# Feed-forward products with high and low activation side by side, joined at eviction

## The diff under test

`UH` and `UL` become two halves of one tile, and `HH` and `HL` too. In the feed-forward, except in `opening`, the high weights multiply both halves in one product of 512 columns into a whole PSUM bank; the low weights still multiply the high half alone, into the first 256 columns. VectorE adds the two halves of the bank with a reduction as it evicts. The gate tiles are scaled by `RSTD` in a further operation; the other half is not scaled any more, and `RSTD` is applied to the output tiles instead.

```diff
-        UH, UL = sb("UH", [P, DK, T], FR), sb("UL", [P, DK, T], FR)
+        UHL = sb("UHL", [P, 2, DK, T], FR)
+        UH, UL = UHL[:, 0], UHL[:, 1]
...
-        HH, HL = overlay("HH", [P, FK, T], 0), overlay("HL", [P, FK, T], FK * T)
+        HHL = overlay("HHL", [P, 2, FK, T], 0)
+        HH, HL = HHL[:, 0], HHL[:, 1]
...
+            def onto_both(n, a, both, start=False, stop=False):
+
+                return nc.tensor.matmul(bank(n).rearrange("p (h t) -> p h t", h=2), a, both, start=start, stop=stop)
...
-                        for i, (a, b) in enumerate(((wh, UH), (wl, UH), (wh, UL))):
-                            for k in range(DK):
-                                last = nc.tensor.matmul(bank(n, 0, T), a[:, k, side * P:(side + 1) * P], b[:, k, :],
-                                                        start=i == 0 and k == 0, stop=i == 2 and k == DK - 1)
+                        cols = slice(side * P, (side + 1) * P)
+                        onto_both(n, wh[:, 0, cols], UHL[:, :, 0, :], start=True)
+                        for k in range(DK):
+                            nc.tensor.matmul(bank(n, 0, T), wl[:, k, cols], UH[:, k, :], start=False, stop=False)
+                        for k in range(1, DK):
+                            last = onto_both(n, wh[:, k, cols], UHL[:, :, k, :], stop=k == DK - 1)
...
-                                for a, b in ((wh, HH), (wl, HH), (wh, HL)):
-                                    last = nc.tensor.matmul(bank(n + side, 0, T), a[:, k, side * P:(side + 1) * P], b[:, k0 + k, :],
-                                                            start=k0 + k == 0 and a is wh and b is HH, stop=k0 + k == FK - 1 and b is HL)
+                                cols = slice(side * P, (side + 1) * P)
+                                if k0 + k == 0:
+                                    onto_both(n + side, wh[:, k, cols], HHL[:, :, 0, :], start=True)
+                                last = nc.tensor.matmul(bank(n + side, 0, T), wl[:, k, cols], HH[:, k0 + k, :], start=False, stop=False)
+                                if k0 + k:
+                                    last = onto_both(n + side, wh[:, k, cols], HHL[:, :, k0 + k, :], stop=k0 + k == FK - 1)
...
+            def halves_sum(dst, n):
+
+                return v_.reduce_sum(dst, bank(n).rearrange("p (h t) -> p t h", h=2), AX.X)
+
+            def add_halves_to_x(name, m):
+                n = first[name] + m
+                part = TMP[:, m % 2, 0:T]
+                wait_product(dve, n)
+                link(halves_sum(part, n))
+                link(v_.tensor_tensor(part, part, RSTD[:], ALU.mult))
+                v_.scalar_tensor_tensor(X[:, m, :], part, 0.5, X[:, m, :], ALU.mult, ALU.add).then_inc(evicted[n % BANKS], 1)
+                wait_evicted(dve, n)
+                add_squares(m)
...
+                def joined(dst, n):
+
+                    wait_product(dve, n)
+                    halves_sum(dst, n).then_inc(evicted[n % BANKS], 1)
...
-                    for side in range(2):
-                        scaled(SILU[:, side, :], n + side)
+                    if j == 0:
+                        for side in range(2):
+                            scaled(SILU[:, side, :], n + side)
+                    else:
+                        for side in range(2):
+                            wait_product(dve, n + side)
+                            link(halves_sum(SILU[:, side, :], n + side))
+                        for side in range(2):
+                            v_.tensor_tensor(SILU[:, side, :], SILU[:, side, :], RSTD[:], ALU.mult).then_inc(evicted[(n + side) % BANKS], 1)
...
-                    scaled(TMP[:, 0, 0:T], n)
+                    joined(TMP[:, 0, 0:T], n)
                     feed.to(s0 + 2 * j + 3)
-                    scaled(TMP[:, 1, 0:T], n + 1)
+                    joined(TMP[:, 1, 0:T], n + 1)
...
-                        add_to_x(name + ".out", 0.5, m)
+                        add_halves_to_x(name + ".out", m)
```

## The computation

```python
def swiglu(x, w_in, w_out):
    a, b = jnp.split(x @ w_in, 2, axis=-1)
    return (jax.nn.silu(a) * b) @ w_out
...
    for l in range(DEPTH):
        x = x + 0.5 * swiglu(rmsnorm(x, ffn1_norm[l]), w_ffn1_in[l], w_ffn1_out[l])
        ...                                   # attention and recurrence branches
        x = x + 0.5 * swiglu(rmsnorm(x, ffn2_norm[l]), w_ffn2_in[l], w_ffn2_out[l])
```

## Baseline

| What | Value |
|---|---|
| median of three runs | 2747.86 us |
| profiled execution, its own time | 2747.19 us |
| profiled execution, span | 2745.4 us |
| TensorE busy | 2688.4 us (98%) |
| VectorE busy | 1834.1 us (67%) |
| ScalarE busy | 1303.7 us (47%) |
| chain that ended last, share by engine | TensorE 84%, VectorE 9%, ScalarE 4% |
| of it, input products of the feed-forwards (L1070) | 31% |
| of it, output products of the feed-forwards (L1091) | 16% |

### Profiler output for the unedited kernel

One profiled execution on the slowest core, in us unless ns is written; L12 is line 12 of the kernel. 1 busy time (PEld: TensorE's weight loads), 2 busy tenths in 40 slices (PEclk: granted clock), 3 DMA queues, 4 the chain that ended last, 5 costly groups with the idle time before them and its releaser, 6 DMA issues.

```text
span 2745.4 us, 51059 instructions
## 1 busy us (share of the span) xinstructions
PE 2688.4 (98%) x21952; PEld 2569.7 (94%) x21952; DVE 1834.1 (67%) x3008; ACT 1303.7 (47%) x1867; POOL 73.1 (3%) x70
## 2 busy tenths in 40 slices
PE   8999999999999999999999999999999999999998
PEld 8999899999999889999999888799999998888997
DVE  5678666666676776767666547766666754776665
ACT  5445544444444555444544335544454433554443
POOL 0000100000000010000000001100000000110000
PEclk9999999999999999999999999999999999999999
DMA  7554466556556355555564654455555565444653
GB/s 268 185 177 128 139 181 195 189 188 198 194 173 185 108 169 185 174 195 188 192 208 161 198 140 128 119 175 197 188 177 190 176 202 147 139 107 160 199 189 104
DMA packets 481376, 474.60 MB, mean 173 GB/s; under 512 B 47104, under 2 KB 464512, under 8 KB 481024
## 3 DMA queue, kind: packets, MB, share of 16 engines
q1 hardware_dynamic: 477568, 460.85, 52.9%
q0 software_dynamic: 3584, 10.49, 1.4%
HBM read 465.01 MB, written 6.29 MB: 172 GB/s over the span
## 4 chain that ended last, share of the span: by engine, by line
PE 84%; DVE 9%; ACT 4%; issue 2%; DMA 1%; DVEq 0%; SPq 0%; ACTq 0%
PE ps L1070 31%; PE ps L971 30%; PE ps L1091 16%; DVE WL L1927 2%; PE ps L1132 2%; ACT WH L1541 2%; PE ps L1177 1%; DVE REGION L2082 1%; PE ps L1018 1%; DVE MX L2089 1%; DVE REGION L2115 1%; PE ps L1022 1%; PE ps L1213 1%; PE ps L1014 0%; DVE U L1891 0%
## 5 line engine op out<-in xcount | busy, mean ns | idle before, releaser
L1927 DVE TENSOR_TENSOR WL<-RAW,WH 128x2048 fp32r<-128x2048 f32 (+2 forms) x390 | 871.8, 2241 | 459.7 <-ACT WH L1541 457.8
L1541 ACT ACTIVATE WH<-RAW 128x2048 fp32r<-128x2048 f32 (+2 forms) x398 | 737.6, 1867 | 149.4 <-DMA RAW<-in_w_in 77.0
L1091 PE MATMUL ps<-HH,WH 128*128 128x256 f32 x1408 | 388.6, 276 | 0.0
L1091 PE MATMUL ps<-HH,WL 128*128 128x256 f32 x1408 | 388.6, 276 | 0.0
L1091 PE MATMUL ps<-HL,WH 128*128 128x256 f32 x1408 | 388.6, 276 | 0.0
L971 PE MATMUL ps<-UH,WH 128*128 128x256 f32 x1328 | 376.6, 284 | 2.5 <-DVE WL L1927 2.5
L971 PE MATMUL ps<-UL,WH 128*128 128x256 f32 x1328 | 368.8, 278 | 0.0
L971 PE MATMUL ps<-UH,WL 128*128 128x256 f32 x1328 | 367.6, 277 | 0.0
L1070 PE MATMUL ps<-UH,WH 128*128 128x256 f32 x2688 | 363.2, 277 | 1.3 <-DVE WL L1927 1.1
L1070 PE MATMUL ps<-UH,WL 128*128 128x256 f32 x2688 | 360.0, 276 | 0.0
L1070 PE MATMUL ps<-UL,WH 128*128 128x256 f32 x2688 | 359.8, 276 | 0.0
(11 more groups left out here) (334 smaller groups left out, 3633.9 us busy)
## 6 DMA issues: line engine op xcount, KB each, us to landing
RAW<-in_w_ffn_in SPq DMA_DIRECT2D x88, 1024.0 KB, 5.1
RAW<-in_ffn_wi SPq DMA_DIRECT2D x88, 1024.0 KB, 5.0
RAW<-in_w_in SPq DMA_DIRECT2D x86, 1024.0 KB, 5.3
RAW<-in_w_ffn_out SPq DMA_DIRECT2D x32, 1024.0 KB, 5.1
RAW<-in_ffn_wo SPq DMA_DIRECT2D x32, 1024.0 KB, 5.1
RAW<-in_w_out SPq DMA_DIRECT2D x16, 1024.0 KB, 5.2
RAW<-in_w_ffn_out SPq DMA_DIRECT2D x16, 768.0 KB, 4.4
RAW<-in_ffn_wo SPq DMA_DIRECT2D x16, 768.0 KB, 4.4
```

What stands on the lines that cost most here:

```text
L1091: last = nc.tensor.matmul(bank(n + side, 0, T), a[:, k, side * P:(side + 1) * P], b[:, k0 + k, :], start=k0 + k == 0 and a is wh and b is ...
L1541: nc.scalar.activation(split_ap(s, part_high(s)), raw_ap(s), ACT.Copy).then_inc(weights_high, 1)
L1927: v_.tensor_tensor(split_ap(s, part_low(s)), raw_ap(s), split_ap(s, part_high(s)).bitcast(FP), ALU.subtract)\
```

## Timing with the edit

Change in run time: +5.7%.

The changed kernel took 2903.31 us (median of four runs, 2900.28 to 2906.90) against 2747.70 us before. The ratio is 1.0567, with a 95% interval of 1.0549 to 1.0585: slower by about 156 us.

The account below looks back on a forecast made before the run. In the input stage, TensorE without rest and the VectorE-ScalarE ring were taken to run level. Per feed-forward +16, -1.2 and +2 us gave +17, eight times +136, on 2747.70 us: forecast 2882 us, range 2850 to 2905.

Parts of the forecast that it names:

- the +136: Whole kernel: the predicted added time, from +17 us per feed-forward, eight times.
- the ring: Input stage: VectorE and ScalarE make low and high weights by turns; one turn grows from 10.84 to about 12.55 us.
- The loss in the stages: Per feed-forward: ten turns of 1.45 and eleven of 0.27 us give 17.5, less about 1.5: +16 us.
- the slack: Input stage: low weights ready only 1.4 us before TensorE needs them; about 1.5 us taken off per feed-forward.
- the saving on TensorE: Merged products: about 6.7 ns saved per product dropped, at most 27 us for 4,096 pairs; 1.2 us per output stage.
- The ends of the stages: Output stage's last evictions: a sum and two multiplies where one operation stood, adding about 2 us at the end.

## Afterwards

### Why the prediction came true, and which of its terms did not

The prediction said 2882 us, with a range of 2850 to 2905 and slower by far the likeliest; the kernel took 2903.31 us against 2747.70, which lies near the upper end of that range. (Its own terms, 16 - 1.2 + 2 = 16.8 us for each of eight feed-forwards, make 134, which gives 2882; the +136 that it states would give 2884.)

- **The main cause.** The longer evictions lengthened a ring of waits between VectorE and ScalarE, and TensorE then waited for low weights. In the ring, VectorE takes the gate tiles out of PSUM, ScalarE applies SiLU and then writes high weights, and VectorE needs these for the low weights, which stand ahead of its next tiles. With the change whole, but with ScalarE writing its high weights earlier in its list, the kernel took 2792.4 us: 111 of the 156 us came back without one operation of VectorE removed. With the long evictions alone, on the products of before, it took 2890.4 us. With the merged products alone, evicted as before, so that the second halves are computed and never added, it took 2775.3.
- **The length of the ring.** The prediction read one turn of this ring in the trace of before as 10.84 us, with no wait of VectorE for TensorE in it, and added two linked sums of 0.69 us ahead of the gates' multiply and 0.27 us for the second half: 12.55. It measured 12.56. The Trainium skill, "VectorE: DVE Perf Modes", section "The TRN2 errata", gives (N+151)/0.96 ns for a float32 addition of two tensors, an estimate of 424 ns at 256 elements and 691 at 512. By that rule the trace agrees for the 256-element operations of the ring at 417 to 422 ns, and the 512-element reductions, another operation, lie close to it at 684 to 688 ns.
- **The loss in the stages.** The prediction charged 16 us to each feed-forward, 128 in all, for turns that are too long less the slack that was there. The input stages (the products with `w_in`) lengthened by 107.9 us, and the output stages (those with `w_out`) by 23.2, of which 12.6 are the slower products and the other 10.6 low weights that come late near their start: 118.5 us for late low weights in the two. This term was somewhat too large, and the reason is the slack. The low weights came as late as forecast: 17.1 to 17.5 us later at the output stage's second slab, for the 17.5 of the sum. But the prediction took its slack, 1.4 us rounded to 1.5, from the first feed-forward, and in six of the eight the low weights had lain ready for 2.7 us. TensorE reached that slab 14.5 us later in those six, 16.0 in the first and 16.4 in the fifth. In the fifth, TensorE had not been without rest before the change either, as the prediction took it for all: that input stage took 120.4 us where the others took 114.6.
- **The step that failed: the saving on TensorE.** The prediction took 6.7 of the 113.5 ns of a 256-column product for a fixed cost of each product, 27 us to be saved at most, and counted 1.2 us of it in each output stage. There is no such saving. From the start of a 512-column product to the start of the next one it is 229 to 234 ns in the input stages' rows of eight (mean 231.6 in the change with ScalarE writing ahead, where TensorE does not wait), and its 256-column neighbour takes 116 to 118 on average where it took 113.5. The merged products alone, evicted as before, made the span 28.8 us longer, all of it in the two stages. The granted clock in these stages was 1.00 (read in the second feed-forward), the level of 2.4 GHz, so the clock is not the reason. The Trainium skill, "TensorE: Matmul & The Clock Gate", section "Wait — 56ns, not 53.3ns?", has a fixed cost of about 2.5 ns for each matmul and 215.7 ns for 512 columns at 2.4 GHz; the trace does not agree: it shows 229 ns or more, where every product loads weights of its own, and the measurement decides.
- **The ends of the stages.** Two microseconds for each feed-forward, 16 in all, were put down for the longer evictions at the end. The time outside the two stages grew by 26.4 us, 3.3 a feed-forward. The evictions make it: on the products of before it grew by 22.3 us, and with the merged products evicted as before it did not grow. The last two output tiles of a feed-forward show how: VectorE needed 3.05 us from the first of them to the second where it had needed 1.78, and after the first feed-forward, where it had other work queued in front of them, the first slab of products of the next stage took 13.68 us instead of 8.10.

The term for the stages was 9.5 us too large, the saving of 1.2 us eight times was really a loss of 12.6, and the ends cost 10 us more; together that is the distance to what was measured. That the first of these went the other way from the rest, and so kept the time inside the range, was luck. The predicted direction rested on the ring, and that part held.

### What to carry to other kernels

An engine that is busy two thirds of the time can still set the pace, when its list and another engine's list wait for each other in turn: add up one round of such a ring from the timeline, and compare it with the round of the engine it feeds, before anything is added to it. If an operation has to be added, let the partner work one step further ahead first, so that the added time falls into waiting; here that was worth 111 us. The Trainium skill, "Perfetto Trace Analysis", section "Optimization Strategy", says to find the gaps of the engine in question, see which semaphore each waits for, and make those dependencies start sooner; the trace agrees, with the wait for low weights at the merged products of the input stages falling from 58.6 us to none when ScalarE wrote the high weights earlier.

Do not count on fewer, wider products to be cheaper for TensorE where the columns stay the same: here 4,096 merged pairs, evicted as before, made the kernel 27 us slower.

### What the runs showed that had not been expected

A product of 512 columns in this reduced float32 type, with weights of its own each time, stepped at 229 to 234 ns in the input stages' rows of eight, more than two of 256 columns (227 ns at 113.5 each). Beside it the 256-column products slowed to 116 to 118 ns on average. It was the same whether the 512 columns lay in one piece or in two (2775.8 and 2775.3 us for the kernel with merged products alone). The cause was not found.
